# Up projections woven between post-LN merges: ScalarE evacuates their groups in two steps

## The diff under test

In the four woven up slabs a group is no longer touched by VectorE. ScalarE writes max(x, 0) of the bank to sqt, waits for that write, and squares sqt into hq. The bank comes free after the first of the two (s_rel), and the second one (s_hqa) is what the down projection and the next use of sqt wait for. The other up slabs are evacuated as before.

```diff
--- before.py
+++ after.py
@@ -49,6 +49,7 @@
 
 SLABS = ["v", "qk", "r", "wo"] + mlp_stages(0) + ["cg", "h", "bg", "co"] + mlp_stages(1)
 LN_OF = {"wo": 0, "dn03": 1, "co": 2, "dn13": 3}
+WOVEN_UP = ("up00", "up03", "up10", "up13")
 
 
 def linear_order():
@@ -255,6 +256,7 @@
     s_gsd = [sig("s_gsd%d" % i) for i in range(12)]
     s_qsp, s_ksp, s_Sn, s_osb, s_otp = sig("s_qsp"), sig("s_ksp"), sig("s_Sn"), sig("s_osb"), sig("s_otp")
     s_lp = sig("s_lp")
+    s_hqa, s_rel = sig("s_hqa"), sig("s_rel")
     s_sq, s_hq, s_z, s_zb, s_zsq = sig("s_sq"), sig("s_hq"), sig("s_z"), sig("s_zb"), sig("s_zsq")
     s_stat, s_msq, s_var, s_lnl, s_rstd = sig("s_stat"), sig("s_msq"), sig("s_var"), sig("s_lnl"), sig("s_rstd")
     s_d, s_n, s_lxb, s_y = sig("s_d"), sig("s_n"), sig("s_lxb"), sig("s_y")
@@ -272,6 +274,10 @@
     slot = {name: j % NSLOT for j, name in enumerate(SLABS)}
     wts = lambda name: ring[:, slot[name]]
     landed = lambda name: s_ring[slot[name]].got(name)
+
+    def hidden(name, t, m):
+
+        return (s_hqa if name in WOVEN_UP else s_hq).got(name, t, m)
 
     def lin_bank(i):
         return i % 5
@@ -511,7 +517,7 @@
                 elif name[:2] == "dn":
                     src = hq[t]
                     if m == 0:
-                        pe.wait_ge(*s_hq.got("up" + name[2:], t, 0 if t == SMP else 7))
+                        pe.wait_ge(*hidden("up" + name[2:], t, 0 if t == SMP else 7))
                 elif name == "co":
                     src = hq[t]
                     if m == 0:
@@ -531,7 +537,7 @@
                                             rhs=src[:, c, :], start=(c == 0), stop=(c == NCH - 1))
                 ins.then_inc(*s_lp.tick(name, t, m))
                 if name[:2] == "up":
-                    held[b] = s_hq.got(name, t, m)
+                    held[b] = s_rel.got(name, t, m) if name in WOVEN_UP else s_hq.got(name, t, m)
                 elif name == "cg":
                     held[b] = s_cg.got(t, m)
                 elif name == "h":
@@ -751,10 +757,35 @@
                 continue
             name, t, m = LIN[i]
             b = lin_bank(i)
-            if name[:2] == "up":
+            if name in WOVEN_UP:
+                j = s_rel.n
+                act.wait_ge(*s_lp.got(name, t, m))
+                if m == 0:
+                    if name[3] == "3":
+                        act.wait_ge(*s_lp.got("dn" + name[2] + "2", t, 0 if t == SMP else 7))
+                    else:
+                        act.wait_ge(*s_lp.got("wo" if name == "up00" else "co", t, 0 if t == SMP else 7))
+                if t == 0 and m < 2:
+                    if name == "up00":
+                        act.wait_ge(*s_og.got(SMP, 0))
+                    elif name[3] == "3":
+                        act.wait_ge(*s_hq.got("up" + name[2] + "2", SMP, 0))
+                    else:
+                        act.wait_ge(*s_u.got(3, 7))
+                elif m < 2 and t < SMP or t == SMP:
+                    act.wait_ge(*s_hqa.got(name, t - 1, 6 + m))
+                else:
+                    act.wait_ge(*s_hqa.got(name, t, m - 2))
+                act.activation(out=sqt[j % 2][:, :], in_=pb[b][:, :], func=AF.Relu).then_inc(*s_rel.tick(name, t, m))
+                act.wait_ge(*s_rel.got(name, t, m))
+                out, sl = (hq[t], sqt[j % 2][:, :].rearrange("p (c n) -> p c n", c=NCH)) if t == SMP else (hq[t][:, m, :], sqt[j % 2][:, :])
+                act.activation(out=out, in_=sl, func=AF.Square).then_inc(*s_hqa.tick(name, t, m))
+            elif name[:2] == "up":
                 j = s_sq.n
                 act.wait_ge(*s_lp.got(name, t, m))
-                if j >= 2:
+                if m < 2 and t == 0 and name[3] == "1":
+                    act.wait_ge(*s_hqa.got("up" + name[2] + "0", SMP, 0))
+                elif j >= 2:
                     act.wait_ge(s_hq.sem, j - 1)
                 act.activation(out=sqt[j % 2][:, :], in_=pb[b][:, :], func=AF.Square).then_inc(*s_sq.tick(name, t, m))
             elif name in LN_OF:
@@ -780,7 +811,7 @@
                 j = s_cg.n
                 act.wait_ge(*s_lp.got(name, t, m))
                 if j < 2:
-                    act.wait_ge(*s_hq.got("up03", SMP, 0))
+                    act.wait_ge(*s_hqa.got("up03", SMP, 0))
                 else:
                     act.wait_ge(s_u.sem, j - 1)
                 act.activation(out=sqt[j % 2][:, :], in_=pb[b][:, :], func=AF.Copy).then_inc(*s_cg.tick(t, m))
@@ -1015,13 +1046,12 @@
             name, t, m = LIN[i]
             b = lin_bank(i)
             ps = pb[b][:, :]
+            if name in WOVEN_UP:
+                continue
             if name[:2] == "up":
                 dve.wait_ge(*s_sq.got(name, t, m))
-                if name[3] != "0":
-                    if m == 0:
-                        dve.wait_ge(*s_lp.got("dn" + name[2] + str(int(name[3]) - 1), t, 0 if t == SMP else 7))
-                elif m == 0:
-                    dve.wait_ge(*s_lp.got("wo" if name == "up00" else "co", t, 0 if t == SMP else 7))
+                if m == 0:
+                    dve.wait_ge(*s_lp.got("dn" + name[2] + str(int(name[3]) - 1), t, 0 if t == SMP else 7))
                 out = hq[t] if t == SMP else hq[t][:, m, :]
                 sl = sqt[s_hq.n % 2][:, :]
                 if t == SMP:
```

## The program it belongs to

```python
def mlp(x, w_up, w_down):
    return jnp.square(jax.nn.relu(x @ w_up)) @ w_down

# in trunk, for each of 2 layers (mixer 0 is gated linear attention, mixer 1 a gated short convolution)
x = layer_norm(ALPHA * x + h, ln1_g[i], ln1_b[i])
x = layer_norm(ALPHA * x + mlp(x, mlp_w_up[i], mlp_w_down[i]), ln2_g[i], ln2_b[i])
```

## Baseline

| what | value |
|---|---|
| median of 3 runs | 1638.87 us (1637.13 to 1665.12) |
| profiled execution: time, span of the slowest core | 1636.82 us, 1635.8 us |
| spans of the eight cores | 1632.2 to 1635.8 us |
| granted TensorE clock, mean of a core | 0.988 to 0.991 |
| busy in the span: TensorE matmul | 1548.6 us (95%) |
| busy: VectorE, ScalarE, GpSimd | 866.4 us (53%), 572.8 us (35%), 259.4 us (16%) |
| chain that ended last, by engine | PE 77%, DVE 9%, issue 6%, DMA 4%, ACT 3%, POOL 1% |

### Its profile

How to read it: one execution, slowest core, us unless ns; L and a number is a source line. 1 busy time by engine, 2 the same in 40 slices (tenths; PEclk the granted TensorE clock), 3 DMA queues, 4 the chain that set the end, 5 groups by cost and what they waited for, 6 DMA issues and landing times.

```text
span 1635.8 us, 25878 instructions; the slowest of 8 cores (1632.2 to 1635.8 us)
## 1 busy us (share of the span) xinstructions
PE 1548.6 (95%) x8718; PEld 732.3 (45%) x8718; DVE 866.4 (53%) x1358; ACT 572.8 (35%) x940; POOL 259.4 (16%) x266
## 2 busy tenths in 40 slices
PE   5999988999999999999999999999999999999994
PEld 1444544444444444444444445444444444444442
DVE  2455655558644443443657655568644443443557
ACT  2466683146510301302455322256401302202555
POOL 2100101332000000000444000165000000000443
PEclk9999999999999999999999999999999999999997
DMA  9333016995331133033006000190333033000112
GB/s 146 51 78 52 3 52 181 228 246 86 52 52 26 27 53 52 0 52 52 1 1 104 1 1 7 13 144 1 52 52 51 3 52 52 1 1 1 52 53 110
DMA packets 48673, 91.75 MB, mean 56 GB/s; under 512 B 2960, under 2 KB 22544, under 8 KB 46496
## 3 DMA queue, kind: packets, MB, share of 16 engines
q0 software_dynamic: 27760, 54.69, 22.7%
q1 hardware_dynamic: 20784, 35.40, 7.0%
HBM read 127.07 MB, written 17.70 MB: 89 GB/s over the span
## 4 chain that ended last, share of the span: by engine, by line
PE 77%; DVE 9%; issue 6%; DMA 4%; ACT 3%; POOL 1%; DVEq 1%; ACTq 0%; SPq 0%; POOLq 0%
PE pb L525 60%; PE pb L379 3%; DVE xf L1002 3%; PE pb L440 2%; DMA ring<-gla_w_in 2%; PE pb L530 2%; DVE xf L1012 2%; PE pb L369 1%; PE pb L482 1%; PE pb L576 1%; DMA S<-sg 1%; PE pb L578 1%; POOL xb L1170 1%; ACT sqt L759 1%; DVE hq L1029 1%
## 5 line engine op out<-in xcount | busy, mean ns | idle before, releaser
L525 PE MATMUL pb<-xb,ring 128*128 128x512 bf16 x2816 | 613.5, 379 | 4.5 <-DVE hq L1076 4.5
L525 PE MATMUL pb<-hq,ring 128*128 128x512 bf16 x2560 | 571.6, 379 | 0.0
L525 PEld LDWEIGHTS pb<-xb,ring 128*128 128x128 bf16 x2816 | 274.5, 98 | 334.6 <-issue 5.9
L525 PEld LDWEIGHTS pb<-hq,ring 128*128 128x128 bf16 x2560 | 249.9, 98 | 298.6 <-issue 0.2
L759 ACT ACTIVATE sqt<-pb 128x512 f32<-128x512 f32 x264 | 156.5, 595 | 582.2 <-PE pb L525 571.2
L1029 DVE SCALAR_TENSOR_TENSOR hq<-pb,sqt 128x512 bf16<-128x512 f32 x264 | 182.2, 691 | 247.3 <-ACT sqt L759 247.3
L1043 DVE TENSOR_TENSOR xf<-xf,pb 128x512 f32<-128x512 f32 x198 | 135.9, 686 | 179.4 <-PE pb L525 174.0
L1170 POOL TENSOR_SCALAR xb<-xf,prx 128x512 bf16<-128x512 f32 x96 | 151.6, 1582 | 293.9 <-DVE xf L1043 270.7
L1047 DVE SCALAR_TENSOR_TENSOR xf<-xf,prx,pb 128x512 f32<-128x512 f32 x96 | 71.7, 747 | 75.3 <-PE pb L525 75.1
L775 ACT ACTIVATE zsq<-xf,prx 128x512 bf16<-128x512 f32 x96 | 69.1, 722 | 96.9 <-DVE xf L1043 66.2
L1012 DVE TENSOR_TENSOR xf<-xf,rst 128x512 f32<-128x512 f32 x128 | 95.2, 745 | 0.0
(11 more groups left out here) (173 smaller groups left out, 1094.5 us busy)
## 6 DMA issues: line engine op xcount, KB each, us to landing
ring<-mlp_w_up POOLq DMA_DIRECT2D x8, 2048.0 KB, 19.7
ring<-mlp_w_down POOLq DMA_DIRECT2D x8, 2048.0 KB, 17.7
S<-sg SPq DMA_DIRECT2D x16, 512.0 KB, 8.7
xf<-xt SPq DMA_DIRECT2D x4, 2048.0 KB, 16.9
gs<-S SPq DMA_DIRECT2D x16, 512.0 KB, 11.9
yt<-xf SPq DMA_DIRECT2D x8, 1024.0 KB, 3.9
ring<-conv_w_in POOLq DMA_DIRECT2D x3, 2048.0 KB, 18.0
xb<-xt POOLq DMA_DIRECT2D x4, 1024.0 KB, 12.4
```

The costliest lines, as they stand in the source:

```text
L525: ins = pe.matmul(pb[b][:, :], lhsT=wts(name)[:, c, m * 128:(m + 1) * 128], rhs=src[:, c, :], start=(c == 0), stop=(c == NCH - 1))
```

## On the chip

New time over old: 0.9963, so close to no change.

The kernel after takes 1633.05 us (median of 7 runs), the kernel before 1638.87 us: a ratio of 0.9963, 95% interval 0.9948 to 0.9978, that is 3.6 to 8.5 us less. Executions disturbed by a lowered clock on one die are left out of every ratio here.

A forecast was written before the change was run, and what follows sets the result against it. TensorE was taken to bound the kernel where the change acts. From 1638.9 us, 5 us of waits saved and 2.5 us given back by ScalarE made 1636.4 us; predicted 1636.5 us, between 1631 and 1644 us.

The forecast's parts named there:

- within 2%: Whole kernel: time within 2% of before, chance 0.96; faster by over 2% 0.01, slower by over 2% 0.03.
- both terms of the sum: Whole kernel: some 5 us saved on TensorE's waits, 2.5 us taken back by ScalarE falling behind.
- VectorE's backlog of work: At tile boundaries: VectorE's backlog makes sums late for TensorE; the change removes about 91 us of VectorE work.
- TensorE as the bound, little to be had: Plain stretch: TensorE busy all 325.40 us; up03 and dn03 weave: 156.39 of 163.70 us, only 7.3 us to save.
- Half of TensorE's 9.1 us of waits: Tile boundaries: waits for xb, 5.9 us, and the sampled tile's zsq, 3.2 us; about half should go, some 5 us.
- ScalarE falls behind and gives 2.5 us back: Woven slots with gain and bias: ScalarE needs 2.2 us against 1.73 us of matmuls, making zsq late; 2.5 us lost.
- The bank comes free after the first pass, and five banks cover the delay.: Woven up groups: the bank is freed after ScalarE's first pass, and five banks cover the delay.
- The strongest way to slower: About eight boundaries: ScalarE's backlog of some 4 us not made up before sums need zsq; 32 us more, 1671 us.

## Review

### Why the prediction was right, and where its sizes and its cause were off

The forecast was 1636.5 us in a range of 1631 to 1644 us, a gain of some 2.4 us; measured were 1633.05 us and a ratio of 0.9963 (0.9948 to 0.9978), about 6 us. The direction and "within 2%" were right, and the gain came where it was placed, at the late sums ahead of tile boundaries. Its size was under half of the measured one, because both terms of the sum erred to the same side, and a range of 13 us covered that. The mechanism named for it, VectorE's backlog of work, was only part of the story.

**Main cause.** VectorE works through its instructions in the order of the program, and the product of each woven up group made it wait for ScalarE's square of that group. In the weaves of up03 with dn03 and up13 with dn13 that square stood behind the logarithm and exponential of a layer norm, and VectorE was idle for 2.13 us just where its work became densest. It carried the delay to the next tile, whose first residual began 4.18 us after the group's matmuls had begun; GpSimd's copy of it (xb) and then TensorE's sum were late, by 1.4 us at each of four tile boundaries. The change takes the product, and the wait with it, out of VectorE's queue: 2.07 us instead of 4.18, and TensorE's waits for xb fall from 5.9 to 0.2 us.

With the same amount of VectorE work put back into the kernel after, but no wait for ScalarE, it still took 1632.27 us; with the wait alone put back it took 1639.28 us, the time of before; with both 1646.03 us. So removing the wait is enough, and removing the work is not. All three were run on ScalarE's two-pass form, and the two are not independent there: once the wait is in the queue, the same work costs 6.75 us more. In the kernel before, where ScalarE does one pass, the wait was not taken out by itself, and neither was the work. Its trace shows VectorE working without a gap after the 2.13 us, so there the work kept it from catching up; how much of the delay the wait alone would have left there is not shown.

One number ties the runs together, the time from the start of a down group's matmuls to the start of its residual, and TensorE's wait at the sum (both from the second weave tile of up03 and dn03):

| kernel | residual after matmuls began, us | wait at the sum, us | time, us |
|---|---|---|---|
| before | 4.18 | 1.41 | 1638.87 |
| after | 2.07 | none | 1633.05 |
| VectorE's load back, no wait | 2.70 | none | 1632.27 |
| before, residual ahead of the layer norm | 2.94 | 0.15 | 1633.72 |
| wait for ScalarE back, no load | 4.23 | 1.44 | 1639.28 |
| load and wait back | 4.84 | 2.05 | 1646.03 |

In these six kernels the delay is free up to about 2.8 us; each of the four that lie above waits at the sum for what it has more than that (4.18 - 1.41, 2.94 - 0.15, 4.23 - 1.44 and 4.84 - 2.05 all give 2.8).

**TensorE as the bound, little to be had.** Right: in the two plain stretches it is busy for 325.40 of 325.40 us before, and for 324.94 and 325.40 us after, and the 9.1 us of waits were the ceiling of the argument.

**Half of TensorE's 9.1 us of waits (for xb, and for the sampled tile's zsq) should go with VectorE relieved, some 5 us.** The term was too small: 6.9 of the 9.1 us went, 5.7 of the waits for xb and 1.2 at the sampled tile. Nothing in the rows called for a half; the timeline of VectorE ahead of a boundary would have shown that a residual has only to start 1.4 us earlier, and that the product to be removed stands before it at every group. The reason was off too: the term was put down to 91 us of VectorE work taken away, and that work put back without its wait cost nothing that shows. The change in up03 and up13 alone took 1630.32 us, so the gain is made in those two weaves; the 1.2 us at the sampled tile, which that kernel mostly lacks, do not show in the time.

**ScalarE falls behind and gives 2.5 us back.** This is the larger miss: nothing was given back. A slot (one group's turn, eight matmuls or 1.73 us of TensorE) in which ScalarE also applies gain and bias was priced at 2.2 us, with the second pass at 722 ns as for zsq. That is the row of the squares that also read a per-feature number (prx); the trace before has a row of squares without it, and the second pass has none either:

```profile
L777 ACT ACTIVATE zsq<-xf 128x512 bf16<-128x512 f32 x32 | 20.2, 630 | 29.8 <-DVE xf L1045 29.8
```

The pass takes 630 ns, and a slot with gain and bias, first pass and second pass repeats every 1.91 us (next fence). That is still longer than eight matmuls, so ScalarE does fall behind, but the lag is paid for only where the sum needs zsq.

```profile
805.67 0.80 ACT L751 ACTIVATE xb<-xf,prm_s 128x512 bf16<-128x512 f32 x1
806.37 0.57 ACT L779 ACTIVATE sqt<-pb 128x512 f32<-128x512 f32 x1
807.04 0.63 ACT L782 ACTIVATE hq<-sqt 128x512 bf16<-128x512 f32 x1
807.58 0.80 ACT L751 ACTIVATE xb<-xf,prm_s 128x512 bf16<-128x512 f32 x1
...
812.10 0.71 ACT L806 ACTIVATE zsq<-xf,prx 128x512 bf16<-128x512 f32 x1
```

zsq is done at 812.81, and TensorE used it at 813.88: 1.07 us to spare. The lag does show where VectorE waits for it: with VectorE's work and its wait put back, the kernel differs from the one before mainly in ScalarE's second pass, and took 1646.03 us, a ratio of 1.0041 (1.0027 to 1.0056) to before. Two instructions of ScalarE that do not depend on each other overlap, the first pass starting 0.10 us before the one ahead has ended; where the second pass waits for the first, a gap of 0.10 us stands instead. The Trainium skill, page "ScalarE: Activation LUTs", section "What ACT_TABLE_LOAD costs", says that back-to-back activations overlap by about 93 ns, and the trace agrees with its overlap of 0.10 us.

**The bank comes free after the first pass, and five banks cover the delay.** Right, and more than needed: with the bank held until the second pass the kernel took 1631.09 us, 0.9951 (0.9937 to 0.9966).

**The strongest way to slower**, ScalarE's backlog not made up at eight boundaries, 1671 us: no boundary showed it.

A cost that the prediction passed over, a load of ScalarE's function tables for max(x, 0), did not arise: table loads number 13 in both kernels, none at the lines of the two passes. The Trainium skill, page "ScalarE: Activation LUTs", section "Table sets: the hidden batching unit", says that cheap functions such as relu sit in every table set; the trace agrees.

### What to carry to other kernels

Where two engines run in-order queues side by side, look for the wait that one instruction brings into a queue, not only for the time it takes: here 684 ns of work a group cost nothing as long as it waited for TensorE alone, and the wait for the other engine cost the whole 6 us. The two are not independent: with the wait in place, the same work cost 6.75 us more. Ahead of a stall of the bounding engine, follow the late operand back to the first idle gap of its producer, and see what stands in the other queue before the awaited instruction. Reordering one queue (the residual ahead of the layer norm, 1633.72 us) can bring most of what moving work between engines brings.

### What the runs showed of the hardware

A square of a 128x512 tile takes ScalarE 630 ns when it reads SBUF (hq from sqt) and 597 ns when it reads PSUM (sqt from the bank). The type written does not make the difference: a square that reads PSUM and writes bf16, as hq is, takes 596 ns in the same trace (osq, L626). And ScalarE's own wait for its previous instruction costs about 0.2 us against letting them overlap: a gap of 0.10 us in place of an overlap of 0.10 us.
